# Moving the own stage's preparation and chunk 0's load ahead, and keeping the gated rows on chip, in an eight-core RWKV-7 layer kernel

**Profile.** One profiled execution on the slowest core, in us unless ns is written; L12 is line 12 of the kernel. 1 busy time (PEld: TensorE's weight loads), 2 busy tenths in 40 slices (PEclk: granted clock), 3 DMA queues, 4 the chain that ended last, 5 costly groups with the idle time before them and its releaser, 6 DMA issues. The chain is left out here.

```text
span 1583.2 us, 36577 instructions; the slowest of 8 cores (1559.2 to 1583.2 us)
## 1 busy us (share of the span) xinstructions
PE 1342.0 (85%) x15026; PEld 1191.0 (75%) x15026; DVE 983.0 (62%) x1502; ACT 795.5 (50%) x1436; POOL 553.8 (35%) x474
## 2 busy tenths in 40 slices
PE   1599999988989999475999899999999736699996
PEld 0588888877867788375888889888878615599885
DVE  3338877688797520575667576667657433477776
ACT  2446676766754221233666566766655322344433
POOL 3113323333453323243553444543433210043342
PEclk9999999999999999696999999999999958799998
DMA  4324553344458632246122121223211127155650
GB/s 128 87 54 108 123 106 86 105 114 126 146 161 219 179 127 90 77 160 227 57 82 81 58 82 61 78 82 111 68 61 49 42 60 220 38 162 170 190 160 27
DMA packets 158050, 172.66 MB, mean 109 GB/s; under 512 B 8942, under 2 KB 141246, under 8 KB 157886
## 3 DMA queue, kind: packets, MB, share of 16 engines
q1 hardware_dynamic: 157886, 170.32, 37.1%
HBM read 116.69 MB, written 53.61 MB: 108 GB/s over the span
## 5 line engine op out<-in xcount | busy, mean ns | idle before, releaser
L945 PE MATMUL pK<-mix,weights 128*128 128x256 f32 x1536 | 237.3, 306 | 19.4 <-issue 18.4
L945 PEld LDWEIGHTS pK<-mix,weights 128*128 128x128 f32 x1536 | 210.9, 199 | 27.8 <-issue 18.8
L1620 DVE CAST_PREDICATED t<-masks_memory,bank_inv 128x512 f16<-128x512 uint32 x128 | 90.7, 708 | 122.6 <-PE bank_inv L1788 122.5
L1470 POOL TENSOR_TENSOR tT<-att_b,masks_memory 128x1024 f16<-128x1024 f32 x32 | 76.0, 2374 | 258.0 <-PE bank_sol L1806 183.2
L1563 ACT ACTIVATE u<-bank_inv 128x512 f16<-128x512 f32 x192 | 114.8, 598 | 61.5 <-PE bank_inv L1769 50.9
L1946 POOL TENSOR_TENSOR w_split<-w_raw,w_split 128x1024 fp32r<-128x1024 f32 x22 | 77.3, 3514 | 191.9 <-ACT w_split L2069 191.9
L532 POOL TENSOR_TENSOR out_rows<-kk,ex 128x256 f32<-128x256 f32 x64 | 51.3, 802 | 235.5 <-ACT ex L658 212.1
L541 POOL TENSOR_TENSOR mix<-mix_raw,mix 128x1024 fp32r<-128x1024 f32 x30 | 78.6, 2621 | 128.1 <-ACT mix L599 128.1
L1620 DVE CAST_PREDICATED tT<-masks_memory,bank_inv 128x512 f16<-128x512 uint32 x128 | 90.5, 707 | 10.2 <-PE bank_inv L1788 10.1
L1005 PE MATMUL pX<-weights,mix 128*128 128x512 f32 x384 | 92.8, 399 | 0.0
L1005 PE MATMUL pK<-weights,mix 128*128 128x512 f32 x384 | 92.5, 399 | 0.0
(11 more groups left out here) (275 smaller groups left out, 3563.8 us busy)
## 6 DMA issues: line engine op xcount, KB each, us to landing
scratch_rows<-out_rows SPq DMA_DIRECT2D x64, 386.0 KB, 3.6
rows<-scratch_rows SPq DMA_DIRECT2D x32, 772.0 KB, 4.6
w_raw<-in_ffn_w_in_dram SPq DMA_DIRECT2D x44, 512.0 KB, 5.4
w_raw<-in_ffn_w_out_dram SPq DMA_DIRECT2D x22, 512.0 KB, 6.2
xb<-in_x_dram SPq DMA_DIRECT2D x8, 1024.0 KB, 11.9
y_normed<-yT SPq DMA_DIRECT2D x8, 1024.0 KB, 12.7
vals<-values SPq DMA_DIRECT2D x32, 256.0 KB, 5.4
yT<-y_normed SPq DMA_DIRECT2D x7, 1028.0 KB, 8.4
```

Of the source, the lines that this page charges most:

```text
L945: mm = T_.matmul(pK[p % 2][:, 0:T], wk[:, x, p, q, :], mix[tt % 2][:, y, q, :], start=(q == 0 and j == 0), stop=(q == KC - 1 and j == 2))
L1470: G.tensor_tensor(tT16[g][i % 2][:, :, :], att_b[g][:, :, :], start[:, :].unsqueeze(1).to_broadcast([P, GH, C]), ALU.mult).then_inc(tT_rea ...
L1620: V.copy_predicated(halves_of_heads(table, m, part), halves(mask.bitcast(u32), m, part).unsqueeze(1).to_broadcast([P, GH, HC // m, m]), b. ...
```

**Timings so far.**

| | us |
|---|---|
| median of 3 runs (lowest, highest) | 1584.59 (1582.74, 1587.85) |
| profiled execution, its own time | 1584.94 |
| span of its slowest core (7) | 1583.2 |
| spans of the eight cores | 1559.2 to 1583.2 |
| busy on core 7: PE, DVE, ACT, POOL | 1342.0, 983.0, 795.5, 553.8 |

**Computes.**

```
xx = shift_right(x, 1) - x
xr, xw, xk, xv, xa, xg = (x + xx * mu[c] for c in range(6))
r, k, v = xr @ w_rkv[0], xk @ w_rkv[1], xv @ w_rkv[2]
g = sigmoid(xg @ g1) @ g2
...                                        # decay, a, kk from xw, xa, k
_, y = lax.scan(rwkv7_step, zeros, xs)     # state per head, token by token
y = (y - mean) * rsqrt(var + eps) * ln_w + ln_b
bonus = sum(r * k * r_k) * v
out = ((y + bonus) * g) @ w_o
h = h + rms_norm(out, norm_g[1])
gate, up = split(rms_norm(h, norm_g[2]) @ w_in)
gate = conv3(gate) + conv_b
h = h + rms_norm((silu(gate) * up) @ w_out, norm_g[3])
```

**Modification.**

1. **Own preparation.** Everything that `project_own` did ahead of its first matmul is now done inside the last value slots of `project_keys_values`, by functions `own_part(left)` on ACT and DVE (left is the number of value blocks still to come) and by three lines on POOL, where the building of the masks also moves forward by some blocks. The targets are parts of SBUF tensors that earlier work is done with (`arena`, `spare`, `wa`, `hidden`, `mix_even`, `y_both`, `heads`), and each step waits for that work. Only two raw w_r panels are loaded ahead instead of four; panels 2 and 3 are loaded at the start of `project_own`, behind `v_own`.
2. **Chunk 0.** The four DMAs that load chunk 0's rows and values (2 MB) are issued in `project_own`, ahead of the fifth panel's store, into `first_rows`.
3. **Gated rows.** `gated{n}` are SBUF tensors. POOL's gate is cut up: yc times gate at tick "var", then at "recip0" and "recip1" for half of the heads each times yn, plus the bonus. Store and load back are gone.
4. **Credits.** The 37 semaphores of `finish_tokens` are credited by POOL during the recurrence's chunk 1.
5. **Order in `finish_tokens`.** The first split is that of the gated tile 0, then come the eight w_o panels; PE turns the convolution's rows after `project(1)` instead of first; the split of tile 2 moves up behind tile 0's residual; the first FFN panel is split inside tile 2's chain.

```diff
@@ project_keys_values, ScalarE @@
+                def own_part(left):
+                    if left == 6:
+                        act.wait_ge(z_made, CREDIT + KC * NT)
+                        act.wait_ge(own.g1_loaded, 16)
+                        high_own(own.g1_split[HI], own.g1, own.g_hi)
+                        act.wait_ge(own.g2_loaded, 16)
+                        high_own(own.g2_split[HI], own.g2, own.g_hi)
+                    if left == 5:
+                        act.wait_ge(own.ek_loaded, 32)
+                        nc.scalar.activation(own.ek[:, :, 0, :], own.ek[:, :, 0, :], ACT.Exp).then_inc(own.e_ready, 1)
+                    if left == 4:
+                        act.wait_ge(own.raw_ready, 1)
+                        act.wait_ge(v_made, CREDIT + BLOCKS * (NT - 1))
+                        high_own(own.mix[0][HI], own.raw[0], own.mix_hi)
+                    if left == 3:
+                        act.wait_ge(own.raw_ready, 2)
+                        high_own(own.mix[1][HI], own.raw[1], own.mix_hi)
+                        act.wait_ge(own.wr_loaded[0], 16)
+                        high_own(own.wr_first[HI], own.wr[0], own.wr_first_hi)
...
+                        own_part(BLOCKS * NT - (BLOCKS * v + j))
                         take_v(v, j)
@@ project_keys_values, VectorE: own_part @@
+                    if left == 6:
...
+                        V.tensor_tensor(own.xx, own.y[:, :, 0:TO], own.y[:, :, 1:TO + 1], ALU.subtract).then_inc(own.xx_ready, 1)
+                    if left == 5:
+                        dve.wait_ge(own.xx_ready, 1)
+                        blend_own(0, MU_G)
+                    if left == 4:
+                        blend_own(1, MU_R)
+                    if left == 3:
+                        low_own(0)
+                    if left == 2:
+                        low_own(1)
@@ project_own, SyncE @@
-                sp.dma_start(v_tok[:, :, :], v_dram[FIRST:NCH, :, :].rearrange("n q d -> q n d")).then_inc(v_loaded, 16)
+                sp.dma_start(v_tok, v_dram[FIRST:NCH, :, :].rearrange("n q d -> q n d")).then_inc(v_loaded, 16)
+                load_wr(2)
+                load_wr(3)
                 for p in range(KC):
+                    if p == 4:
+                        load_first(nc, sp)
@@ recur, GpSimd @@
-                    pool.wait_ge(yn_ready[g], CREDIT + 2 * (n + 1))
-                    pool.wait_ge(yg_stored[g], CREDIT + 16 * n)
-                    G.tensor_tensor(yg[g][:, :, :], yc[g][:, :, :], yn[g][:, :, :], ALU.mult).then_inc(ya_ready[g], 1)
+                    wait_taken(pool, g, i, "centred")
+                    G.tensor_tensor(gated[n][:, of_pair(g), :], yc[g][:, :, :], owns[n][:, of_pair(g), SG:SG + C], ALU.mult)\
+                     .then_inc(ya_ready[g], 1)
...
-                    elif name == "gate" and full(i):
+                    elif name == "var" and full(i):
                         gate(i, g)
+                    elif name in ("recip0", "recip1") and full(i):
+                        gate_half(i, g, int(name[-1]))
+                    if name == "tok" and i == 1 and g == 0:
+                        for s in later:
+                            pool.sem_inc(s, CREDIT)
@@ finish_tokens, SyncE @@
-                load_g(0)
-                load_g(1)
@@ finish_tokens, TensorE @@
+                project(0)
+                project(1)
                 pe.wait_ge(small_loaded, 48)
                 T_.transpose(bank[6][:, 0:(TAPS + 1) * FC], conv_rows[:, :], k.ident[0:(TAPS + 1) * FC, 0:(TAPS + 1) * FC])\
                   .then_inc(conv_turned, 1)
-                for n in range(OC):
-                    project(n)
-                    if n > 0:
-                        turn(n - 1)
-                turn(OC - 1)
+                turn(0)
+                project(2)
+                turn(1)
+                turn(2)
```

More of the change, by code:

```diff
@@ L238, in constants, with project_keys_values @@
     return k
-def project_keys_values(nc, k, a, weights, own, masks, early, scratch, own_scratch, y_dram, v_dram):
+def project_keys_values(nc, k, a, weights, own, mix_odd, masks, early, scratch, own_scratch, y_dram, v_dram):
     T = TK
@@ L1033, in _, with project_own @@
                 all_slots(slot)
-def project_own(nc, k, a, weights, own, v_dram, own_rows):
+def project_own(nc, k, a, weights, own, load_first, v_dram, own_rows):
     T = TO
```

446 lines of the change are left out of this document (270 added, 176 removed).

**Predicted.** It took the kernel as bound by PE inside its stages and by chains of splits, loads and barriers between them. Terms -17.5 + 0 - 8.0 - 13.9 + 1 - 8.4 = -46.8 from 1584.94 gave 1538 us, range 1529 to 1550.

**After the run.** The edit saved 3.5% of the run time.

Against the kernel before, measured in the same rounds, the changed kernel takes 0.9652 of the time (95% interval 0.9597 to 0.9707); the profiled run took 1530.70 us. A second timing with five rounds gave a median of 1533.71 and a ratio of 0.9693 (0.9675 to 0.9710): some 48.6 us of 1584.35, where 46.8 were forecast. (The median of the first four runs, 1548.14, has two runs in it in which one half of the cores had a lower clock; the ratios leave these out.)

The account below looks back on a forecast made before the run.

Parts of the forecast that it names:

- better case: Whole kernel: 1528 to 1534 us if chunk 0 or PE's clock in the recurrence gives more; chance 0.01.
- Own preparation: Seam ahead of the own stage -17.1, second panel's wait -1.1, later panels' loads +0.7; sum -17.5 us (-18.2 to -14).
- rival (d): Value blocks: a moved wait comes late, preparation isn't covered, its gain falls to 5 or so; 1550 us, chance 0.08.
- Rival (a): Own stage hangs on its loads, panels standing behind v_own; costs 3 to 4 us, 1541, chance 0.11.
- Chunk 0: Recurrence's start: first matmul -1.1 us, early 2 MB issue costs nothing; with +1 for credit increments the part is 0.
- Gate and barrier: End of the recurrence: half gates -2.5, store, landing and credits -5.5; together -8.0 us (-4.9 to -8.3).
- Rival (f): Barrier before the finish doesn't shrink, since the 3.1 us belongs to any first block; 1541, chance 0.05.
- Start of the finish: First w_o matmul 3.55 us after the barrier instead of 17.5, -13.9; +1 for a stall on the norm weights.
- Rival (b): Finish: norm weights land no earlier, PE stalls 2.8 instead of 1 ahead of project(1); 1541, chance 0.12.
- Inside the finish: Tile 2's split moved up, -4.4 and -1.8 for the clock; first FFN panel's split earlier, -2.25; sum -8.4 us.
- Rival (c): Finish: POOL's low part starts first and holds DVE's hn, which ends up to 2.5 us later; 1540.6, chance 0.12.
- (e): Recurrence: half gates delay POOL's z; slower than before only if z came 15 us later; 1590, chance 0.03.

Follow-up runs that it names:

- own_late: Changed kernel with the own stage's preparation only after the last value block; seam ahead of the own stage 22.7 us on every core, +16.7.
- dram_bounce: Changed kernel with the gated rows stored to DRAM and loaded back; +2.5 us to the finish's start, +4.6 to the first w_o matmul, 7.1 in all.
- tile2_late: Changed kernel with tile 2's gated rows split behind tile 0's turned rows, as before; first w_o matmul to the FFN 58.9 us on the mean, +7.3.
- pool_first: Changed kernel with ScalarE's high part of the first output panel one step earlier; FFN starts 53.3 to 54.4 us behind the first w_o matmul, 2.3 more.

**Why the prediction was right, and which steps missed.**

**The time.** 1538 was forecast; the profiled run took 1530.7 and the median of the second timing is 1533.7. Both lie in the better case, 1528 to 1534, to which the prediction gave 0.01, and not for its reasons: neither chunk 0 nor the recurrence gave more on the mean core (the recurrence 557.5 and 556.6 us before, 556.4 and 557.9 after).

**Own preparation: right at the seam.** 17.2 against 17.1, on every core; rival (d) did not come about, and `own_late` shows the cover as the cause. VectorE's last low part ended 11.7 us ahead of the last value block's end, as counted; the end of the chain is GpSimd's, which the count left out, 7 ahead. The wait of 1.08 ahead of the second panel is gone on all cores in both profiles, but the stage's length up to its last matmul goes from 41.0 to 40.4 and 41.2 only. Rival (a) shows on two cores of the first profile (1.73 us ahead of the third panel on core 3, for its load; 1.17 ahead of the first gate matmuls on core 4, where v_own lands 9.0 us after its issue) and on none of the second. What the prediction did not look at is the sixth and the seventh panel: TensorE waits up to 3.6 us there, where the kernel before has up to 1.25, for splits for which ScalarE has waited for the load. On core 1 after:

```profile
675.78 1.06 ACT L1235 ACTIVATE heads_rounded<-xb 128x1024 fp32r<-128x1024 f32 x1 [3.73 <-DMA xb<-in_rwkv_w_rkv_dram]
```

```profile
679.31 3.13 PE L1328 MATMUL pR<-y_both_rounded,heads_rounded 128*128 128x258 f32 x24 [1.81 <-POOL heads_rounded L1221]
```

So -1.1 and +0.7 came out at about -0.2 on the mean of both profiles, near the -0.4 forecast, but not for the forecast's reason. By the prediction's own sign ("PE waiting on a w_r load") this part of the step is wrong.

**Chunk 0: the step that failed.** "Issuing 2 MB ... with only stores behind it: nothing" overlooked that a store frees a row slot: VectorE waits over 1 us for one on seven of the sixteen cores of the two profiles, six of them even (2.93 on core 0), and from the own stage's last matmul to the recurrence's first the even cores lose 1.7 us in both pairs. The gain of 1.1 came where no store was late: the odd cores, of which one had a late store, gain 1.6 and 1.2 on the mean, and the set-up ends last on all cores. On the mean core the sum of this part, 0, came out by luck: the -1.1 became 0.0 and +0.2, and the increments, put at +1, cost nothing.

**Gate and barrier: right, sizes near.** The halves are worth 2.4 (forecast 2.5), though a half operation takes 0.72, not 0.65; the store 2.5 (2.4); the credits 3.6 (3.1), since the first w_o matmul also comes 0.3 later behind the block. Rival (f) is out.

**Start of the finish: right, and +1 too many.** The first w_o matmul came 3.7 us after the start (3.55 forecast). The gain of 13.9 is core 7's, which had waited 17.5; the mean core had waited 14.9, and gained 11.2. The norm weights landed 14.1 us after the start on core 1, inside the 13 to 17.5, and TensorE lost 0.4 us at most, on one core in either profile; I had taken +1. Rival (b)'s wait is real but rare: 1.75 on one core of `dram_bounce`, 1.66 on one core of `tile2_late`, where no gated rows are loaded in front, and at most 0.8 on single cores elsewhere.

**Inside the finish: right, one size off.** Forecast -8.4, measured -9.2 on the mean. The weight split is worth 2.3 (2.25 forecast), the split of tile 2 about 7.2 where I had 6.2. The term that was too small is the clock's 1.8: I compared 13.71 with half of 23.76, but the first of those two tiles itself starts at the lower clock (12.8 to 13.7 us on the cores of the first profile after, then 11.0 to 11.2 for the second). Rival (c) was decided by the order of issue, 0.22 us in favour of hn on all eight cores, and a hold at this place was priced by `pool_first`: 2.3 us.

**Which core is last: wrong.** I had core 7 at the end; it was core 1 in the first profile after, and core 7, by 0.1 us, in the second. Core 7's 62.3 us are 51.7 in the seams and the FFN, 3.0 in the value blocks and 7.6 in the recurrence, and the last two move by chance from one execution to the next. The timing's 48.6 us agree with the seams of the odd cores, 49.2 and 47.0, and the forecast's 46.8 with them, since it was added up from an odd core's rows; the even cores had less to gain ahead of the finish (13.6 and 13.1 us from its start to the first w_o matmul, where the odd ones had 16.2 and 16.0) and lost with chunk 0. The rival of slower, (e), showed z later by 2.2 of the 15 us that it needed.

**What to carry to other kernels.**

A stage that ends with one engine full and the others idle is the place for the next stage's preparation, and the gain is nearly the whole chain, if the chain's last step, on whichever engine, ends ahead of the full engine's last work. A large load that is moved ahead costs whatever waits for the stores behind it in the queue, at the place where it is put: ask of each such store who waits for its landing: here a row slot (2.9 us) or the end of the stage (7.4). With eight cores and one time, compare seams on all cores before a difference on the slowest is explained.

**What the runs showed of the hardware that I had not expected.**

Three of the 16 blends of the earlier trace rows took 2.46 to 2.56 us each and the others 0.48, beside GpSimd's three splits; in the value blocks, with GpSimd idle, all 16 take 0.48 (minimum, median and maximum in ns, core 7 before, core 1 after):

```profile
L1181 DVE SCALAR_TENSOR_TENSOR mix_raw_own<-xx_own,vec,heads x16: 474/478/2559, 649.5 to 661.6; 128x258 f32<-128x258 f32 x16
```

```profile
L946 DVE SCALAR_TENSOR_TENSOR arena<-arena,vec,heads x16: 478/482/490, 598.8 to 604.8; 128x258 f32<-128x258 f32 x16
```

So about 6.1 of the preparation's 17 us were waits behind GpSimd, and the blends take half as long in their new place. `own_late` supports it: two of GpSimd's splits fall beside the blends there, and two blends are long (2.45 and 2.56).

In the recurrence, up to the gated chunks, GpSimd's z comes every 14.6 us; nearly every eighth step takes 15.0 to 16.9, and 18.7 to 20.1 on up to three cores of eight, others in each execution (in the first profile before cores 0 and 7 at one such step and 3 at a later one; in the second cores 5 and 6, and 1; in the second after cores 2, 4 and 6, in the first none). In all nine of these the granted clock falls to 0.50 behind a pause of TensorE, as shown above for core 7; in three ordinary eighth steps, of 15.0 to 15.5 us (core 1 of the first profile before, cores 1 and 5 of the first after), it stays at 1.00. Why there, no run tells.

The odd cores end their value blocks later than the even ones, by 4.8 to 13.7 us on the mean of four in all 14 profiles (641.6 and 630.5 in the first before, 642.5 and 630.6 in the second after). It is most of the distance between them at the end: 11.0 of 16.5 us in the first before, 11.9 of 12.0 in the second after. No run here was made on its cause.
